# Banks, hold times, copies and issue slots in the mixer of a two-layer hybrid decoder

### What does this kernel compute?

```python
proj = modulate(rmsnorm(x, norm_mix), sh2, sc2) @ w_in        # (B, L, 8208)
z, xbc, dt_raw, sc_b, sc_c, sc_h, gate_ssd, gate_sc = split(proj)
# SSD branch
xbc_c, new_buf_xbc = causal_dwconv(xbc, buf_xbc, ssd_conv_w)  # width 4, with carried state
xs, bs, cs = split(silu(xbc_c + ssd_conv_b))
dt = softplus(dt_raw + ssd_dt_bias)
y, s_new = ssd_scan(xs, dt, a, bs, cs, s0)                    # chunks of 128 tokens
y = (y + xs * ssd_d) * silu(z)
y = group_rmsnorm(y, ssd_norm, 4)
y_ssd = y @ w_out_ssd
# short convolution branch, width 3
u, new_buf_sc = causal_dwconv(sc_c * sc_h, buf_sc, sc_conv_w)
y_sc = (sc_b * u) @ w_out_sc
# merge
merged = sigmoid(gate_ssd) * y_ssd + sigmoid(gate_sc) * y_sc
x = x + g2 * (merged @ w_o)
```

### Which lines change?

Seven edits. (1) The matmuls that sum a chunk's squares for the group norm write bank 7 instead of 5. (2) The sample's x groups alternate between banks 5 and 6 for four of their blocks. (3) The sample's c copy has two buffers. (4) In tile 0 (and for gd and od in tile 3) gates and outputs go by token tile: two groups of gates of one tile and the two outputs on them, then the other tile. (5) Other hold times feed the choice of banks, with a table of its own for tile 0. (6) The square sums of the next norm (GpSimd) move to other slots, around the last chunk, and the norm's sum and rsqrt to slots d0 + 4 and d0 + 5. (7) The load of the convolution state is a step of its own, three slots ahead of the end of the FFN, and no longer waits for the FFN's last group.

```diff
--- before.py
+++ after.py
@@ -57,7 +57,8 @@
 
 GROUP_US = {512: 1.73, 128: 0.45}
 HELD_US = dict(sc=(2.2, 1.4), sh=(6.9, 4.2), sb=(3.2, 2.8), gs=(3.1, 2.7), os=(1.5, 1.5), gd=(1.5, 1.2), od=(0.8, 0.8), wo=(1.5, 1.5))
-HELD_SMP_US = dict(sc=(1.4, 3.0), sh=(1.9, 2.2), sb=(4.0, 3.1), gs=(3.0, 1.7), os=(2.9, 1.0), gd=(2.5, 1.8), od=(0.9, 1.0), wo=(1.5, 1.5))
+HELD_TILE0_US = dict(sc=(1.8, 1.5), sh=(7.9, 5.4), sb=(2.2, 3.0), gs=(1.7, 2.1), os=(1.0, 1.3), gd=(1.1, 0.9), od=(0.8, 0.8), wo=(0.9, 0.8))
+HELD_SMP_US = dict(sc=(1.4, 3.0), sh=(1.9, 2.2), sb=(4.0, 3.1), gs=(0.8, 1.6), os=(0.9, 1.1), gd=(0.9, 0.9), od=(3.0, 3.0), wo=(1.5, 1.5))
 
 
 def cast_group(b):
@@ -225,12 +226,12 @@
 
         b = min(range(4), key=lambda i: self.held[i])
         self.clock = max(self.clock, self.held[b]) + GROUP_US[NT[q]]
-        self.held[b] = self.clock + (HELD_SMP_US if q == SMP else HELD_US)[kind][cc]
+        self.held[b] = self.clock + {SMP: HELD_SMP_US, 0: HELD_TILE0_US}.get(q, HELD_US)[kind][cc]
         return b
 
     def gated(self, l, k, half, gate, out, wg, wo, tl):
 
-        order = [(q, cc) for q in tl for cc in range(2)] if len(tl) == 1 else [(q, cc) for cc in range(2) for q in tl]
+        order = [(q, cc) for q in (tl if k == 0 else tl[::-1]) for cc in range(2)]
         for two in (order[:2], order[2:]):
             for q, cc in two:
                 self.group(gate, l, q, 2 * half + cc, wg, cc, self.pick(gate, q, cc))
@@ -247,7 +248,7 @@
             for cc in range(2):
                 for q in tl:
                     m = 2 * bi + cc
-                    self.group("x", l, q, m, n, cc, (5 if q == SMP else m % 4) if k == 0 else nb % 6)
+                    self.group("x", l, q, m, n, cc, ((6 if m in (1, 3) else 5) if q == SMP else m % 4) if k == 0 else nb % 6)
                     nb += 1
             if bi % 2 == 0:
                 zn = self.mix(l, k, C_Z, bi // 2)
@@ -317,9 +318,9 @@
             self.put(d0, "ssmp", l)
         nid = (1, k + 1) if k < 3 else (2, 2)
         for j, it in enumerate(self.sums(l, *nid, "pool")):
-            self.put(c0 + (25 + 2 * j) * u, *it)
-        self.put(d0 + 2 * v, "st", (l,) + nid, 5)
-        self.put(d0 + 3 * v, "rs", (l,) + nid, 5)
+            self.put(c0 + (25 + j if j < 4 else 30 + j) * u if j < 6 else d0 + j - 4, *it)
+        self.put(d0 + 4, "st", (l,) + nid, 5)
+        self.put(d0 + 5, "rs", (l,) + nid, 5)
         for j, it in enumerate(self.applies(l, *nid)):
             self.put(d0 + (14 + j if k < 3 else 8 + 2 * j), *it)
         if k < 3:
@@ -384,6 +385,7 @@
             for p in range(4):
                 self.put(f + 2 + 3 * p, "xst", l, 2, p)
                 self.put(f + 16 + 3 * p, "xst", l, 3, p)
+            self.put(e - 3, "csl", l)
             for s in self.S[d:e]:
                 if s["si"] == 0:
                     self.put(s["i"], "sq", (l, 1, 0), s["m"], "dve")
@@ -1081,7 +1083,7 @@
                         chunk_state(it[1], 1)
                 elif step == "g":
                     pe.wait_ge("sq", (it[1], 1))
-                    group_norm(5, "pgn", it[1], ("yn", (it[1], 1)))
+                    group_norm(7, "pgn", it[1], ("yn", (it[1], 1)))
                 elif step == "f1":
                     pe.wait_ge("sqS", it[1])
                     group_norm(4, "pgnS", it[1], ("ynS", it[1]))
@@ -1218,9 +1220,9 @@
             l, k, m, i = s["l"], s["k"], s["m"], s["i"]
             ac.wait_ge("psc", i)
             if k == SMP:
-                if m > 0:
-                    ac.wait_ge("shm", AT["sh", l, k, m - 1])
-                ac.acopy(s_tmp[0][:], pb(s["bank"], 128), "scc", i)
+                if m > 1:
+                    ac.wait_ge("shm", AT["sh", l, k, m - 2])
+                ac.acopy(s_tmp[m % 2][:], pb(s["bank"], 128), "scc", i)
             else:
                 if m >= 2:
                     ac.wait_ge("shm", AT["sh", l, k, m - 2])
@@ -1382,7 +1384,7 @@
                     chunk_cast(it[1], 1)
                     chunk_sq(it[1])
                 elif step == "g":
-                    gn_rstd(5, "pgn", "ga", it[1])
+                    gn_rstd(7, "pgn", "ga", it[1])
                 elif step == "f0":
                     l = it[1]
                     ac.wait_ge("ysz", l)
@@ -1562,7 +1564,7 @@
                     ve.wait_ge("ast", (l, 0))
                 ve.wait_ge("scc", AT["sc", l, k, m])
                 ve.wait_ge("psh", i)
-                ve.tt(pv[:, :, 2:10], seq3(s_tmp[0][:]), seq3(ps), ALU.mult, "shm", i)
+                ve.tt(pv[:, :, 2:10], seq3(s_tmp[m % 2][:]), seq3(ps), ALU.mult, "shm", i)
                 return
             ve.wait_ge("scc", AT["sc", l, k, m])
             ve.wait_ge("psh", i)
@@ -1784,7 +1786,7 @@
                     c = it[1]
                     l, k, ci = c
                     ve.wait_ge("ga", c)
-                    normed(5, yg, lambda m: sz(l)[:, m, 128 * ci:128 * ci + 128], l, "yn", lambda h: (c, h))
+                    normed(7, yg, lambda m: sz(l)[:, m, 128 * ci:128 * ci + 128], l, "yn", lambda h: (c, h))
                 elif step == "f0":
                     l = it[1]
                     ve.wait_ge("sadd0", (l, NS - 1))
@@ -2033,12 +2035,13 @@
             elif kind == "p" and i in (24, 36):
                 sp.wait_ge("pu", i)
                 x_in((i - 24) // 12)
-            elif kind == "mb":
-                l = s["l"]
+            for it in s["bg"]:
+                if it[0] != "csl":
+                    continue
+                l = it[1]
                 for p in range(4):
                     for k in (2, 3):
                         sp.wait_ge("xst%d%d" % (k % 2, p), (l, k))
-                sp.wait_ge("pd", i - 1)
                 X = EXT[l]
                 sp.dma(X["css"][:], css_in[l], "csxl", (l, "css"))
                 sp.dma(X["csx"][:], csx_in[l], "csxl", l)
```

### What did one profiled run look like?

How to read it: one execution, slowest core, us unless ns; L and a number is a source line. 1 busy time by engine, 2 the same in 40 slices (tenths; PEclk the granted TensorE clock), 3 DMA queues, 4 the chain that set the end, 5 groups by cost and what they waited for, 6 DMA issues and landing times.

```text
span 3649.0 us, 59770 instructions; the slowest of 8 cores (3626.0 to 3649.0 us)
## 1 busy us (share of the span) xinstructions
PE 3490.2 (96%) x22207; PEld 1760.2 (48%) x22207; DVE 1728.4 (47%) x3538; ACT 1492.6 (41%) x2634; POOL 808.2 (22%) x988
## 2 busy tenths in 40 slices
PE   5999999899999999999999999998999999999998
PEld 2545445544444455554445544455444444555443
DVE  3332226758586843323223222376677776432333
ACT  4221206656565653213213112266575756431222
POOL 1110110443434340101101101024252525200000
PEclk9999999999999999999999999999999999999999
DMA  8898995676666556868746667444858564554353
GB/s 157 151 138 151 145 153 148 175 227 216 209 215 190 169 129 128 137 104 136 130 83 126 125 125 143 89 144 126 258 183 245 183 197 141 131 100 87 57 123 86
DMA packets 139493, 543.83 MB, mean 149 GB/s; under 512 B 17712, under 2 KB 19408, under 8 KB 137168
## 3 DMA queue, kind: packets, MB, share of 16 engines
q0 software_dynamic: 54560, 230.81, 39.0%
q1 hardware_dynamic: 84656, 309.20, 26.0%
HBM read 717.43 MB, written 91.05 MB: 222 GB/s over the span
## 4 chain that ended last, share of the span: by engine, by line
PE 74%; DVE 9%; ACT 8%; DMA 5%; issue 4%; POOL 1%; DVEq 0%; SPq 0%; POOLq 0%; ACTq 0%
PE psum L515 74%; DMA ws<-ffn_w_gu 4%; ACT E L512 1%; ACT Rb L512 1%; DVE n_tmp L503 1%; ACT L512 1%; DVE E L503 1%; DVE MT L494 1%; ACT y_sq L512 1%; DVE sT L494 1%; DVE psum L494 1%; ACT psum L512 1%; ACT n_tmp L512 1%; DVE yg L503 1%; DVE yg L494 1%
## 5 line engine op out<-in xcount | busy, mean ns | idle before, releaser
L515 PE MATMUL psum<-P,ws 128*128 128x512 bf16 x5120 | 1152.8, 382 | 35.9 <-DMA ws<-ffn_w_gu 17.4
L515 PE MATMUL psum<-Q,ws 128*128 128x512 bf16 x5120 | 1144.3, 381 | 21.7 <-DMA ws<-ffn_w_gu 6.8
L515 PEld LDWEIGHTS psum<-P,ws 128*128 128x128 bf16 x5120 | 494.4, 98 | 614.3 <-issue 64.2
L515 PEld LDWEIGHTS psum<-Q,ws 128*128 128x128 bf16 x5120 | 493.5, 98 | 593.0 <-issue 35.6
L494 DVE TENSOR_TENSOR hid<-f_sg,psum 128x512 bf16<-128x512 f32 (+1 forms) x440 | 266.9, 607 | 907.8 <-PE psum L515 861.9
L515 PE MATMUL psum<-hid,wdq 128*128 128x512 bf16 (+1 forms) x3520 | 651.0, 347 | 0.0
L512 ACT ACTIVATE f_sg<-psum 128x512 f32<-128x512 f32 (+1 forms) x440 | 233.3, 531 | 818.3 <-PE psum L515 818.1
L515 PEld LDWEIGHTS psum<-hid,wdq 128*128 128x128 bf16 x3520 | 314.1, 98 | 330.0 <-issue 0.4
L503 DVE SCALAR_TENSOR_TENSOR x<-psum,modT,x 128x512 f32<-128x512 f32 x192 | 143.9, 750 | 464.5 <-PE psum L515 464.4
L494 POOL TENSOR_TENSOR E<-t_ac,Rb 128x512 f32<-128x512 f32 x136 | 140.6, 1058 | 360.5 <-DVE t_de L494 334.8
L512 ACT ACTIVATE n_tmp<-x 128x512 f32<-128x512 f32 x216 | 133.6, 624 | 210.0 <-DVE x L503 176.6
(11 more groups left out here) (212 smaller groups left out, 3544.5 us busy)
## 6 DMA issues: line engine op xcount, KB each, us to landing
ws<-wscr SPq DMA_DIRECT2D x336, 512.0 KB, 4.8
ws<-ffn_w_gu POOLq DMA_DIRECT2D x176, 512.0 KB, 9.8
wdq<-ffn_w_down POOLq DMA_DIRECT2D x64, 704.0 KB, 8.3
ws<-w_ada POOLq DMA_DIRECT2D x72, 512.0 KB, 7.2
Rb<-ascr SPq DMA_DIRECT2D x64, 512.0 KB, 5.3
wscr<-w_in POOLq DMA_DIRECT2D x50, 512.0 KB, 13.2
xscr<-x SPq DMA_DIRECT2D x32, 512.0 KB, 7.8
x<-xscr SPq DMA_DIRECT2D x32, 512.0 KB, 8.5
```

The costliest lines, as they stand in the source:

```text
L515: self.put(self.e.matmul(out, lhsT=lhsT, rhs=rhs, start=start, stop=stop), name, key)
```

### How long did it take before?

| | us |
|---|---|
| median of 3 runs | 3653.37 |
| lowest, highest run | 3651.42, 3704.78 |
| the profiled execution: time | 3650.56 |
| its span on the slowest core (core 1) | 3649.0 |
| TensorE busy, matmuls | 3490.2 |
| VectorE busy | 1728.4 |
| ScalarE busy | 1492.6 |
| GpSimd busy | 808.2 |

### What did the forecast say?

The prediction took TensorE's stream as the bound. Savings of 14 + 5 + 5 + 6 = 30 us in idle time, with 7 us given back, made 23 us less: 3630 us, between 3608 and 3650.

### Did it help?

The edit hardly moved the run time (+0.25%).

| | before | after |
|---|---|---|
| median of all 8 runs each | 3680.18 | 3661.73 |
| lowest run | 3647.04 | 3658.75 |
| profiled execution: time | 3650.56 | 3658.75 |
| its span on the slowest core | 3649.0 | 3657.2 |

The changed kernel is slower by a quarter of a per cent: the ratio is 1.0025, with a 95% interval of 1.0015 to 1.0035, or 9 us (0.0025 times 3653).

What follows compares the result with a forecast made beforehand.

Steps and rivals of the forecast that it cites:

- TensorE's stream bounds the kernel: Whole kernel: TensorE busy 96% of the span, matmuls 74% of the wait chain; only idle time in the two mixers can move.
- 14 of the 18.2 us of waits for Btok: Group-norm sums in the mixers: moving them from bank 5 to bank 7 takes 14 us off TensorE's Btok waits.
- about 6 us less on p_sg and vTs: Gate groups: new order and hold times choose banks better; 6 us off waits of 8.9 + 6.9 + 5.2 us.
- forecast for the other side: Short sample gate pairs and later GpSimd square sums stall TensorE about 1.5 us in 24 gate halves: 36 us lost, 3666 us.
- about 5 us less on ySacc: Sample's x group: state load three groups earlier and a second bank take about 5 us off waits of 5.3 us.
- about 5 us less on s_tmp: Sample's c copy: two copies instead of one take about 5 us off waits of 7.8 us.
- the square sums only as a risk: Later square sums on GpSimd: named with the sample gate pairs in the slower case, 36 us against 23 won.
- 7 us for new waits on VectorE: First mixer's start, VectorE at seven and eight tenths: part of TensorE's gain turns into waits for it, 7 us given back.

### Why was the prediction wrong?

The prediction was 3630 us (3608 to 3650), 23 us less than before. The kernel got 9 us slower, a ratio of 1.0025 (1.0015 to 1.0035).

The main cause is two of the seven edits, each of which opened a new wait of TensorE: the new order of the SSD branch's gate and output groups in tile 3 (with the sample's hold times for them), and the early load of the convolution state. Put alone into the kernel before, they gave 1.0037 (1.0019 to 1.0056). Taken out of the changed kernel, they left 0.9996 (0.9986 to 1.0006).

A third edit, the new slots of the square sums, ate most of what the rest of the change gained. With all three taken out the mean span of a core was 8.9 us (give or take 1.2) below that of the kernel before, with only the first two out 2.6 us (give or take 1.6). So the gain was there, but it was some 9 us and not 30.

1. **The prediction said that TensorE's stream bounds the kernel and the change can only move idle time: right.** VectorE's and ScalarE's busy times stayed within 2 us, and idle time rose from 142.7 to 151.0 us (mean over the cores), with the time up by about 9 us.

2. **It took 14 of the 18.2 us of waits for Btok off: this step failed in size.** The waits for Btok (ScalarE's copy of the next chunk's B out of the shared bank) vanished, but at the same matmuls, the group-norm sums, TensorE now waits 11 to 12 us for y_sq. These are the squares that ScalarE makes from Y; the sums need them in any bank. The trace of before named Btok because ScalarE's copy ended last, some tenths of a microsecond after the squares. At 1240 us on core 1 the squares end at 1240.20 and the copy at 1240.67:

```profile
1239.06 1.14 ACT L512 ACTIVATE y_sq<-yg 128x512 bf16<-128x512 f32 x2
1240.11 0.56 ACT L509 COPY Btok<-psum 128x512 bf16<-128x512 bf16 x1
...
1240.82 0.61 PE L515 MATMUL psum<-y_sq,ones_b 128*128 128x128 bf16 x8 [2.95 <-ACT Btok L509]
```

What went in fact was the one wait of 0.8 to 1.0 us in each of the tiles 1 to 3 and a few tenths of most longer ones: 6.2 us on core 1, 7.4 us as a mean over the cores. The mistake was to price a wait at its full length without asking what the instruction would wait for next.

3. **It counted about 6 us less on p_sg and vTs from the new order and hold times: wrong in sign, and the first main cause.** In tile 0, whose gates and outputs were reordered too, the waits for p_sg on ScalarE (the gates that it moves out of PSUM) fell by 1.6 us per layer; those named p_sg on VectorE rose from 6.9 to 8.2 us in all, and vTs stayed at 5.2. In tile 3 the waits for ScalarE's p_sg rose from 0 to 5 us per layer, and another 1.3 us of waits for xS came, while 2.0 us for P and Q went. Four short sample groups in a row last 2.0 us on TensorE, and then it runs out of free banks. In the later gate halves each small gate on ScalarE stands behind a 0.81 us modulation of the next norm, which waits for GpSimd; in the first half, with the longest wait (1.73 us), it stands behind the last chunk's group norm and a table load of 1.28 us. With the old order and hold times in tile 3 alone, the changed kernel measured 0.9996 (0.9980 to 1.0011). The prediction named this danger, short groups that give ScalarE less time, and counted it only as a smaller gain. Its forecast for the other side put a stall of 1.5 us at 24 gate halves. Only 16 pair prompt and sample groups, and the stall came in the 8 of tile 3, 9.9 us in all.

4. **It counted about 5 us less on ySacc from the early state load and the second bank: the wait went, the gain did not, and the load is the second main cause.** The load was treated as free. It was issued at 495 us instead of 570, because the SP queue has nothing else that holds it back, and with it came the 512 KB of the sample's state behind it, together 1 MB. The DMA engines were at a share of 0.9 to 1.1 there, with the first FFN's weights and the casts. On core 1 the load of the convolution state (csx) took 27.0 us to land instead of 6.0, and the last two loads of the FFN's down weights (wdq) took a median of 13.8 us instead of 8.4. TensorE waited 5.5 us for wdq where it had waited 0.4 (means over the cores), and the time from the start to the end of the first mixer's tile 0 grew by 3.9 us. In layer 1 the same load landed in 5.0 us and no wdq wait came; three casts followed it there too, but the DMA share was 0.4 to 0.7 in the 60 us after it. With the load put back, the changed kernel measured 1.0004 (0.9990 to 1.0018), and ySacc cost only 0.4 us on average, with the second bank still there. The Trainium skill says in "DMA: Bandwidth & Descriptors", section "Queues, rings and completion order", that a DMA engine takes turns between the queues that have work, packet by packet. The trace agrees in so far as loads on both the SP queue (27.0 us) and the GpSimd queue (13.8 us) landed late.

5. **It counted about 5 us less on s_tmp, the copy of the sample's c: too high.** It fell from 7.8 to 6.6 us. With two buffers for this copy the shortest of the three waits per layer went, and a wait of 0.5 us on p_c stands at its place; those of 1.9 and 1.4 us stayed unchanged.

6. **It mentioned the square sums only as a risk, and put them at nothing in the sum.** GpSimd's last square sum for the next norm, moved behind two merges, made the largest item that was not in the list before, 13.5 us on n_sq, 1.6 us or more in each tile. Its price depends on what else is in the kernel. With the square sums put back alone, the kernel stayed at 1.0032 (1.0014 to 1.0051), since waits for Cp (4.2 us), p_sg, P and Q took the place. With the order and the load out as well, putting them back took another 6 us off the mean core span (from 2.6 to 8.9 us below before).

7. **It gave back 7 us for new waits on VectorE: they did not come.** From the first mixer on, TensorE's waits on VectorE came to 35.7 us before and 35.4 after (means over the cores). Those on GpSimd rose from 4.2 to 13.5 us.

Still open: the split of the loss between the gate order and the load. Each of them put back alone brought the changed kernel to within the noise of before (0.9996 and 1.0004), and the two put back together gained only a little more, so their costs do not add. Open too is which part of the rest of the change makes the 9 us.

### What carries over to other kernels?

- Before you book a wait as a gain, read what the instruction would wait for next. A wait is put down to its last releaser, and a second one can end a few tenths of a microsecond earlier: 18.2 us on one name became 12 us on another at the same matmuls.
- An edit that costs nothing beside other faults can cost once they are mended. The square sums looked free while the new gate order and the early load were in, and cost about 6 us without them.
- If you take a wait away from a queue that runs ahead, its load goes as early as the queue reaches it, not to the slot in which it is written. Look at what the DMA engines carry at that time.
- Short matmul groups put in a row need their consumers free in that very stretch. With the new order the waits for gates fell by 1.6 us in tile 0, where its share was not tested by itself, and rose by 5 us in tile 3, where each gate stood behind another instruction.

### What did the runs show of the hardware?

A nearly full set of DMA engines passed a delay on. The state load, 1 MB in all, was issued at 495 us, and on core 1 had landed by 533 us (36.8 us for its last part, s0A). Yet the wdq loads issued at 532.9 and 542.4 us were the ones that made TensorE wait, at 547 and 556 us. There was no slack before 560 us in which the backlog could drain: the DMA share was 1.03 at 525 to 540 us and 0.93 at 550 to 560 us, where the kernel before had 1.13 and 0.25. With the load put back behind the FFN's last group, the two wdq loads landed in a median of 9.5 us instead of 13.8.

The granted clock dipped around the stall of 4.09 us on wdq: it was 0.83 in the 10 us from 550 to 560 us, against 1.00 there in the kernel before. The kernel before had the same 0.83 from 570 to 580 us, around its 3.99 us wait on ySacc. So this dip only moved with the wait.
